# A bounded gather of expert rows, and column groups of TensorE for the eight sample rows, in a one-layer decoder step

### What is the reference?

```python
D_MODEL, SEQ, DEC_BATCH, N_EXPERTS, TOP_K = 1024, 512, 8, 32, 4

def layer_forward(x, c, ...):                     # once for the prompt, once for the samples
    h = rms_norm(x, norm1_g) * (1.0 + sc1) + sh1
    proj = h @ w_in
    q, k, v = jnp.split(proj[..., :3 * ATTN_WIDTH], 3, axis=-1)      # ATTN_WIDTH = 512
    ...                                           # norm and rotary of q, k; attention; RWKV-7 group
    x = x + gt1 * (jnp.concatenate([attn, rw], axis=-1) @ w_out)
    h2 = rms_norm(x, norm2_g) * (1.0 + sc2) + sh2
    x = x + gt2 * moe_ffn(h2, ...)

def moe_ffn(h, ...):
    top_val, top_idx = lax.top_k(xt @ router_w + router_b, TOP_K)
    top_w = jax.nn.softmax(top_val, axis=-1)
    ...
    def expert_block(args):
        e, toks = args
        gu = x_pad[toks] @ w_gu[e] + b_gu[e]
        gate = jnp.minimum(gu[:, :D_EXPERT], SWIGLU_LIMIT)
        up = jnp.clip(gu[:, D_EXPERT:], -SWIGLU_LIMIT, SWIGLU_LIMIT)
        act = (up + 1.0) * gate * jax.nn.sigmoid(gate * SWIGLU_ALPHA)
        return act @ w_down[e] + b_down[e]
    y = jnp.zeros((n_tok + 1, D), jnp.float32).at[slot_tok].add(outs.reshape(-1, D) * slot_w[:, None])
```

### Which lines change?

It has two parts. First, a lane without a token is given an index beyond the last of the 520 rows (the index that the sum already used for it), and the gather gets a bound on the index, with lanes beyond it left out; the gathered tile is set to zero once at the start of the expert stage, and two VectorE operations that made the old index are gone. Second, the sample tile's units of q, k, v and w_out are issued as four matmuls of 128 columns per k step, each into its own group of 32 PSUM partitions. ScalarE brings the four pieces back side by side, in four copies per unit; for w_out these eight copies are new and go by way of the x2 tile.

```diff
@@ projection, ScalarE
-                nc.scalar.copy(qk_of(n, t)[0:r, :], m.bank[4 + u % 4][0:r, :]).then_inc(proj_copied, 1)
+                if t < NT:
+                    last = nc.scalar.copy(qk_of(n, t)[0:r, :], m.bank[4 + u % 4][0:r, :])
+                else:
+                    for j in range(4):
+                        last = nc.scalar.copy(qk_of(n, t)[0:r, j * P:(j + 1) * P], m.bank[4 + u % 4][32 * j:32 * j + r, 0:P])
+                last.then_inc(proj_copied, 1)
@@ projection, TensorE
                 for k in range(KT):
-                    last = nc.tensor.matmul(m.bank[4 + u % 4][0:r, :], m.ht[:, k, cols_of(t)], w[:, k, :],
-                                            start=(k == 0), stop=(k == KT - 1))
+                    if t < NT:
+                        last = nc.tensor.matmul(m.bank[4 + u % 4][0:r, :], m.ht[:, k, cols_of(t)], w[:, k, :],
+                                                start=(k == 0), stop=(k == KT - 1))
+                        continue
+                    for j in range(4):
+                        last = nc.tensor.matmul(m.bank[4 + u % 4][32 * j:32 * j + r, 0:P], m.ht[:, k, cols_of(t)],
+                                                w[:, k, j * P:(j + 1) * P], start=(k == 0), stop=(k == KT - 1))
@@ mix_and_route, ScalarE, after the root of tile t
+                if t == NT - 1:
+                    for n in range(2):
+                        act.wait_ge(q["out_mm"], 2 * NT + n + 1)
+                        for j in range(4):
+                            last = nc.scalar.copy(m.x2[0:NB, NT, n * 512 + j * P:n * 512 + (j + 1) * P],
+                                                  m.bank[(2 * NT + n) % 4][32 * j:32 * j + NB, 0:P])
+                        last.then_inc(q["sample_out"], 1)
@@ mix_and_route, VectorE
-                    dve.wait_ge(q["out_mm"], 2 * t + n + 1)
-                    link(V.tensor_mul(m.x2[0:r, t, c], m.bank[(2 * t + n) % 4][0:r, :], (m.gate_row if t < NT else row_s[:, 0, :])[0:r, c]))
+                    if t < NT:
+                        dve.wait_ge(q["out_mm"], 2 * t + n + 1)
+                    else:
+                        dve.wait_ge(q["sample_out"], n + 1)
+                    link(V.tensor_mul(m.x2[0:r, t, c], m.bank[(2 * t + n) % 4][0:r, :] if t < NT else m.x2[0:r, t, c], (m.gate_row if t < NT else row_s[:, 0, :])[0:r, c]))
...
-            link(V.tensor_scalar(ocmp_f, found, -1.0, 0.0, ALU.add, ALU.max))
-            link(V.tensor_copy(m.gather_idx[:, :], ocmp_f))
@@ mix_and_route, TensorE: out_tile, as in the projection
+                        for j in range(4):
+                            last = T.matmul(m.bank[i % 4][32 * j:32 * j + r, 0:P], m.ct[:, k, cols_of(t)],
+                                            m.w_out[n][:, k, j * P:(j + 1) * P], start=(k == 0), stop=(k == KT - 1))
@@ experts, GpSimd
-            pool.wait_ge(q["ones_set"], 3)
+            nc.gpsimd.memset(xg, 0.0).then_inc(q["ones_set"], 1)
+            pool.wait_ge(q["ones_set"], 4)
             def gather(b):
                 pool.wait_ge(q["xt_psum"], b + 1)
-                nc.gpsimd.tensor_copy(idx, m.gather_idx[:, bass.ds(b, 1)]).then_inc(q["idx_copied"], 1)
+                nc.gpsimd.tensor_copy(idx, m.sum_idx[:, bass.ds(b, 1)]).then_inc(q["idx_copied"], 1)
...
                 nc.gpsimd.indirect_dma_start(out=xg, out_offset=None, in_=m.h2_dram,
-                                             in_offset=bass.IndirectOffsetOnAxis(ap=idx, axis=0)).then_inc(q["xg_in"], 16)
+                                             in_offset=bass.IndirectOffsetOnAxis(ap=idx, axis=0),
+                                             bounds_check=TOK - 1, oob_is_err=False).then_inc(q["xg_in"], 16)
```

More of the change, by code:

```diff
@@ L1501, in mix_and_route @@
         blk_hot = a.take((NT + 1) * TOPK, 2 * BLOCKS)
-        names = ("rows_in consts_in bias_in out_mm x2_done squared ms_done root_done h2_done h2_out "
+        names = ("rows_in consts_in bias_in out_mm sample_out x2_done squared ms_done root_done h2_done h2_out "
                  "h2t_psum h2t_copied logit_mm logit_read top_done exp_done chosen_done rank_mm rank_read count_mm slots_done "
@@ L1728, in out_tile @@
                     for k in range(KT):
-                        last = T.matmul(m.bank[i % 4][0:r, :], m.ct[:, k, cols_of(t)], m.w_out[n][:, k, :],
-                                        start=(k == 0), stop=(k == KT - 1))
+                        if t < NT:
+                            last = T.matmul(m.bank[i % 4][0:r, :], m.ct[:, k, cols_of(t)], m.w_out[n][:, k, :],
+                                            start=(k == 0), stop=(k == KT - 1))
+                            continue
+                        for j in range(4):
+                            last = T.matmul(m.bank[i % 4][32 * j:32 * j + r, 0:P], m.ct[:, k, cols_of(t)],
+                                            m.w_out[n][:, k, j * P:(j + 1) * P], start=(k == 0), stop=(k == KT - 1))
                     last.then_inc(q["out_mm"], 1)
@@ L2210, in program @@
         m.weights = sb("weights", [P, (NT + 1) * TOPK])
-        m.gather_idx = sb("gather_idx", [P, BLOCKS], I32)
         m.sum_idx = sb("sum_idx", [P, BLOCKS], I32)
```

### What does the profiler show before the change?

How to read it: one execution, slowest core, us unless ns; L and a number is a source line. 1 busy time by engine, 2 the same in 40 slices (tenths; PEclk the granted TensorE clock), 3 DMA queues, 4 the chain that set the end, 5 groups by cost and what they waited for, 6 DMA issues and landing times. The chain is left out here.

```text
span 1989.6 us, 27968 instructions
## 1 busy us (share of the span) xinstructions
PE 1763.9 (89%) x10263; PEld 1298.5 (65%) x10263; DVE 1472.0 (74%) x1331; ACT 1036.5 (52%) x923; POOL 309.1 (16%) x218
## 2 busy tenths in 40 slices
PE   4399999976697883999999999999999999999992
PEld 0044577643595442788888888788887888888871
DVE  0165344446765444899999999999999999999983
ACT  1011222243231231777777777777777777777760
POOL 0000000001400201022112121221222212222110
PEclk8699999966798995999999999999999999999996
DMA  9841311120002317899999999999999999999954
GB/s 380 333 151 40 102 49 48 70 88 27 22 5 100 100 65 289 308 373 383 379 379 372 388 386 380 383 379 381 383 378 390 380 378 381 379 387 381 376 194 159
DMA packets 113511, 523.64 MB, mean 263 GB/s; under 512 B 14120, under 2 KB 16466, under 8 KB 79368
## 3 DMA queue, kind: packets, MB, share of 16 engines
q1 hardware_dynamic: 100784, 484.72, 62.0%
q0 software_dynamic: 9360, 34.08, 6.9%
q10 hardware_dynamic: 3304, 3.95, 0.6%
HBM read 492.03 MB, written 30.65 MB: 263 GB/s over the span
## 5 line engine op out<-in xcount | busy, mean ns | idle before, releaser
L2016 DVE TENSOR_TENSOR ex_weights_lo<-weight_ring,ex_weights_hi 128x2048 fp32r<-128x2048 f32 x256 | 574.2, 2285 | 4.5 <-ACT ex_weights_hi L1954 1.2
L1954 ACT CAST ex_weights_hi<-weight_ring 128x2048 fp32r<-128x2048 f32 x256 | 487.3, 1913 | 120.2 <-PE banks L2125 91.3
L2104 PE MATMUL banks<-ex_weights_hi,ex_rows_hi_lo 128*128 128x512 f32 x2048 | 516.7, 395 | 3.3 <-ACT ex_weights_hi L1954 3.3
L2104 PEld LDWEIGHTS banks<-ex_weights_hi,ex_rows_hi_lo 128*128 128x128 f32 x2048 | 381.6, 189 | 88.0 <-issue 6.8
L2021 DVE TENSOR_TENSOR ex_weights_lo<-weight_ring,ex_weights_hi 128x2048 fp32r<-128x2048 f32 x128 | 293.2, 2295 | 52.6 <-ACT ex_weights_hi L1961 52.6
L1961 ACT CAST ex_weights_hi<-weight_ring 128x2048 fp32r<-128x2048 f32 x128 | 244.7, 1914 | 101.2 <-PE banks L2104 101.2
L2104 PE MATMUL banks<-ex_weights_lo,ex_rows_hi_lo 128*128 128x512 f32 x1024 | 276.4, 392 | 0.0
L2125 PE MATMUL banks<-ex_weights_hi,ex_rows_hi_lo 128*128 128x512 f32 x1024 | 258.5, 395 | 2.1 <-ACT ex_weights_hi L1961 2.1
L2125 PEld LDWEIGHTS banks<-ex_weights_hi,ex_rows_hi_lo 128*128 128x128 f32 x1024 | 190.6, 189 | 54.2 <-issue 13.2
L2104 PEld LDWEIGHTS banks<-ex_weights_lo,ex_rows_hi_lo 128*128 128x128 f32 x1024 | 193.4, 189 | 41.6
L2125 PE MATMUL banks<-ex_weights_lo,ex_rows_hi_lo 128*128 128x512 f32 x512 | 137.0, 389 | 0.0
(11 more groups left out here) (351 smaller groups left out, 1788.9 us busy)
## 6 DMA issues: line engine op xcount, KB each, us to landing
weight_ring<-in_moe_w_gu SPq DMA_DIRECT2D x256, 1024.0 KB, 10.9
weight_ring<-in_moe_w_down SPq DMA_DIRECT2D x128, 1024.0 KB, 10.8
weight_ring<-in_w_ada SPq DMA_DIRECT2D x8, 3072.0 KB, 30.6
weight_ring<-in_w_in SPq DMA_DIRECT2D x6, 2048.0 KB, 20.8
weight_ring<-in_cache_k SPq DMA_DIRECT2D x24, 256.0 KB, 3.1
weight_ring<-in_cache_v SPq DMA_DIRECT2D x24, 256.0 KB, 3.4
arena<-in_x_prompt SPq DMA_DIRECT2D x8, 512.0 KB, 37.0
weight_ring<-in_w_out SPq DMA_DIRECT2D x2, 2048.0 KB, 12.5
```

What stands on the lines that cost most here:

```text
L1954: nc.scalar.copy(hi_of(i), raw_chunk(m, i)).then_inc(q["gu_hi"], 1)
L2016: V.tensor_sub(lo_of(i), raw_chunk(m, i), plain(hi_of(i))).then_inc(q["gu_lo"], 1)
L2104: last = T.matmul(m.bank[n], x[:, i, :], w[:, n * 512:(n + 1) * 512], start=False, stop=(i == GU - 1 and w is lo))
```

### What were the times without the change?

| Reading | Value |
|---|---|
| time of the profiled execution, its span | 1991.43 us, 1989.6 us |
| busy PE (matmul), DVE, ACT, POOL | 89%, 74%, 52%, 16% of the span |
| mean granted TensorE clock | 0.929 of full speed |
| projection: units of q, k, v on PE (L393) | 109.6 to about 218.4 us |
| w_out units on PE (L1729) | 651.3 to about 738.5 us |
| expert stage, first instruction to the last add's issue | 777.7 to 1954.6 us |
| POOL memset of 128x1024 float32 (L1904) | 0.95 us |
| DVE split of 2048 columns (L2016, L2021) | 574.2 us and 293.2 us in total, 2285 and 2295 ns each |

### What did the forecast say?

The prediction took the sample units to be bound by PE's column stream. It summed 13 us in projection, 9 us in mixing and 0.4 us for the index, with almost nothing from the gather, to about 22 us: 1968 us, range 1960 to 1981.

### Faster or slower?

The edit saved 0.79% of the run time.

The kernel after takes 1972.34 us (median of 4, 1970.62 to 1978.70), beside 1991.17 us for the kernel before (median of 4, 1986.34 to 1992.79). The medians lie 18.8 us apart. The estimated ratio is 0.9921, with a 95% interval of 0.9897 to 0.9944, which is 11 to 20 us. The profiled execution of the kernel after is its slowest, with a span of 1976.9 us against 1989.6 us.

What follows compares the result with a forecast made beforehand.

Steps and rivals of the forecast that it cites:

- 2.3 us for a sample unit: Projection and mixing: time taken for a sample unit of 64 short passes, between 1.7 us by columns and 4.1 us by issue.
- the pace of issue: Sample units: if issuing short passes sets the pace, a unit takes 4.1 us and the gain is only 13 us.
- Forecast 13 us: Projection: three sample units save 4.6 us each, less about 0.4 us for four copies in the last one.
- The four copies behind the last unit: End of the projection: the copies in the last sample unit cost about 0.4 us of the saving.
- Forecast 9 us: Mixing: tile 3's transposes can begin near 729.5 us, when its norm is there, instead of 738.42 us, saving 9 us.
- 0.4 us for the index: Index: it loses two operations, which saves 0.4 us.
- a clock that falls on the short passes: Sample units: if the clock falls on their short passes, the gain is smaller, 13 us.
- it saves almost nothing: Gather in the expert loop: almost no saving, since no engine waits for the rows there; GpSimd waits 396.4 us.
- The saving of 1 to 2 us: First gather, the only one waited for (17.26 us): fewer rows may take 1 to 2 us off it.
- 1 us for the memset: Ahead of the first gather: the new memset adds about 1 us.
- The slower case: Expert stage: a bounded gather delaying each of 32 blocks by 1 us would give 2000 us; chance of slower 0.04.

### Why the prediction of about 22 us less came close, and which of its terms were off

**The main cause.** The gain is the sample rows' matmuls in four column groups. A unit with eight stationary columns took 7.03 us, as long as a unit of the prompt with 128: its time went with the 512 moving columns and not with the stationary ones. Split into four pieces of 128 columns, each in its own group of 32 output partitions, the unit fell from 7.03 us to 1.93 us. It is the groups running at once, and not the cutting: with the same 64 short passes on one group of partitions a unit took 7.15 us, and the kernel 1.0015 times the time before. The column groups without the new gather gave the whole gain, 1971.34 us beside 1990.29 us, at a ratio of 0.9888 (0.9867 to 0.9909).

**What a unit costs.** The forecast chose 2.3 us for a sample unit, between 1.7 us (column time, from the modulation's matmuls in four groups) and 4.1 us (issue of short passes). From its start to the next unit's start the sample unit of q takes 1.87 us (141.88 to 143.75 us), close to the column time; the pace of issue that the forecast feared did not show. The Trainium skill, page "TensorEngine Tiling (Array Packing)", section "Theoretical Speedup", gives up to 4 times for a small dimension of at most 32; the trace agrees, with 6.86 us to 1.87 us from start to start, 3.7 times.

**The projection.** Forecast 13 us, measured 13.31 us (110.82 to 97.51 us), the same in the kernel with the column groups alone. That it came so near is partly luck, as misses cancel. The three units gave 15.0 us (6.86 less 1.87, three times) where the forecast had 13.8. Against that, the first prompt units ran slower: the copy behind the fourth came 30.65 us after the stage's first matmul where it had come after 29.19 us, at a granted clock of 0.90 instead of 0.95. Code does not explain that, since the kernel with the bounded gather alone, whose projection is the old one, needed 30.69 us at 0.90, and 112.32 us for the stage. Against that stage, which began as slowly, the column groups gave 14.81 us. The Trainium skill, page "TensorE: Matmul & The Clock Gate", section "What's actually happening", says that how many matmuls run slow at a start varies between runs of one kernel; the traces agree, with 27.78 to 30.69 us for the same four units in six kernels, at clocks of 1.00 to 0.90. The four copies behind the last unit cost 0.52 us, where the forecast had 0.4 (PE's idle time at the stage's end went from 1.95 to 2.47 us). Together that is 13.0 us.

**Mixing and routing.** Forecast 9 us, and 0.4 us for the index; measured 6.96 us: here the forecast was too high. It said that without the two w_out units ahead of them the transposes of tile 3 would start when VectorE's norm is there, and this held. PE was free at about 720.5 us, and the transposes waited for the norm until 723.01 us; against the start of the stage they came 8.82 us earlier (87.13 to 78.31 us). The two index operations that are gone gave 0.47 us (from ScalarE's copy of the slot weights to the last index cast 1.36 us instead of 1.83 us).

Two things behind the transposes took part of this back. The logits of tile 3, behind 2.50 us of idle time on PE, took 3.62 us at a granted clock of 0.50, where they had taken 1.97 us at 1.00: 1.65 us lost at 1.2 GHz instead of 2.4 GHz. The forecast had thought of a clock that falls on the short passes, and not on what runs behind them. And the index matmuls at the stage's end took 7.29 us instead of 6.63 us. That is not the change's doing, since they took 7.71 us with the bounded gather alone and 7.60 us with the short passes on one group. The sum is 8.82 + 0.47 - 1.65 - 0.66 = 6.98 us, nearly what was measured.

That the idle time made the clock fall is argued from the rows and was not tried by itself. With the column groups for w_out alone (1981.57 us) the same 2.50 us and the same 3.62 us appeared; in the three kernels without them the logits took 1.97 us. But with the column groups of all units and the old gather, where PE sat idle for 0.89 us, the clock fell too, just at the end of the logits: they took 2.13 us, and what ran behind them had 0.50. Stretches at the slow clock also fall on code that the change does not touch: the pair of w_out that took 15.60 us in the kernel before took 13.90 us, with the same code, beside the bounded gather. So the stage is best judged over all runs: 125.9 to 126.5 us in three kernels without w_out's groups, 117.3 to 120.3 us in three with them, a gain of 6 to 9 us.

**The gather.** The forecast that it saves almost nothing was right. It moves 8.25 MB less, which at the 380 GB/s of most slices of the expert stage looks like 22 us, but in the expert loop no engine waits for the gathered rows; only the first gather is waited for, 17.7 us. The bounded gather alone gave a ratio of 0.9999 (0.9984 to 1.0014), and the loop stayed at 1175 us in every kernel that was run (1173.0 to 1175.3 us). The loop is set by PE, busy 1152 of 1175 us, with VectorE at 1083 us. The saving of 1 to 2 us that was forecast for the first gather, against 1 us for the memset, can't be seen: from the stage's start to the first transposes the old gather took 13.2 to 13.7 us in four kernels, the bounded one 13.19 and 14.58 us in two.

**The slower case.** The forecast feared a bounded gather that delays each of 32 blocks by 1 us. A cause for that exists, for a bounded gather occupies GpSimd 2.65 us instead of 1.01 us. It did not reach the time, because GpSimd had time to spare: it still waited 459.6 us in total for the row tile to be free and 377.5 us for the expert's results (440.2 us before).

**From 1968 us to the 1972 us measured.** The parts that the change leaves alone move more than the rest of the difference: attention with RWKV-7 took 424.5 to 435.9 us in the six profiled executions, at granted clocks of 0.89 to 0.86: 11.4 us between identical pieces of code. It took 432.7 to 435.9 us in the three kernels with w_out's groups and 424.5 to 433.3 us in the three without, so whether the change itself lowers the clock there stays open. It also stays open whether the gather's own share in the sum of both parts is a small loss or nothing: the intervals of the kernel after (0.9897 to 0.9944) and the column groups alone (0.9867 to 0.9909) overlap.

### What carries over to other kernels?

A matmul with few stationary columns pays for every moving column; if its output rows fit into 32 partitions, cut the moving side into four and give each piece its own column group, as long as the engine behind it can take the pieces (four copies of 0.26 us here). Before counting saved bytes as time, look at who waits for them: 8.25 MB, about half of the gather's bytes, were worth nothing where TensorE was 98% busy. And a faster unit ahead of a wait lengthens the idle time there, so compare what runs next at both clocks before adding up the gain; here the logits behind it ran 1.65 us longer in two kernels of three.

### What did the runs show of the hardware?

- A lane that the bound leaves out still costs a packet. The software queue carried 9360 packets with and without the bound, and 2016 of them became packets under 512 bytes, with 8.25 MB less. That is the number of lanes without a token: 32 blocks of 128 lanes less 520 tokens times 4 experts.
- The bounded gather took GpSimd longer to issue, 2646 ns in the mean against 1014 ns.
- Going from full-width matmuls to four column groups and back cost little: 1.87 us from start to start, against 1.72 us of column time estimated from the modulation, where four side-by-side passes of 512 columns started every 0.43 us.
